# Attention in plain fp32 products, two heads at a time, with x loaded once and turned back on chip

## Chip, cores and metric

The kernel runs on the 8 cores of one Trainium2 chip. Every core gets all the weights and computes 64 of the 512 tokens; the cores don't talk to each other. The time is device microseconds of the slowest core. The engines are TensorE (PE, its weight loads PEld), VectorE (DVE), ScalarE (ACT), GpSimd (POOL) and SyncE (SP), whose queue issues the loads.

## The reference

One layer: RMSNorm, causal attention with a forget gate, its output projection and a residual add, RMSNorm, a gated feed-forward block and a residual add, and a last RMSNorm. Shapes are D = 2048, 512 tokens, 4 heads of 256, D_FF = 5632, all fp32.

```python
h = _rmsnorm(x, norm_mix)
proj = h @ w_in                       # queries, keys, values, and one gate logit per head
q = _heads(proj[..., :A]) * (HEAD_DIM ** -0.5)
k = _heads(proj[..., A:2 * A])
v = _heads(proj[..., 2 * A:3 * A])
cum = jnp.cumsum(jax.nn.log_sigmoid(f_logit), axis=1)
logits = q @ k.T + cum[:, :, t0:L, None] - cum[:, :, None, :L]
p = jax.nn.softmax(jnp.where(kpos <= t, logits, -jnp.inf), axis=-1)
x = x + _merge_heads(p @ v) @ w_out
h = _rmsnorm(x, norm_ffn)
x = x + (jax.nn.silu(h @ w_gate) * (h @ w_up)) @ w_down
return _rmsnorm(x, final_norm)
```

## The kernel before

**No core computes keys or values of all tokens.** For its 64 tokens a core computes queries and multiplies them with the transposed key weights, head by head, so that scores are products of a small matrix (128 rows of x's width by 64 tokens and head) with x itself. In the same way the softmax weights are multiplied with x first (`weigh`), and the result with the value weights (`value`). x is needed in two layouts for this: transposed, with D on the partitions (`xT`, four tiles), for gates and scores, and in natural order, with tokens on the partitions (`x`, four tiles), for the weighted products.

**Tiles and slots.** Weights and x come as tiles of 1 MiB (128 partitions by 2048 fp32) in the order of the list `LOADS`: the four tiles of xT, the eight of the query weights, the eight of the key weights, then in turn one tile of x and two of the value weights, then the output projection (8), gate and up (88), down (44). All go through one queue, SP's, at most three in flight (`WINDOW`). They land in a ring of 17 slots (`SLOTS`); which load takes whose slot is fixed by `placed` from the estimates in `freed_at`, and SP waits in program order until the tile there before is used (`until_used`: the semaphore `unit_used` counts half tiles that TensorE has used, `s_lo` the pieces of x that are split).

**Order on TensorE.** First 16 gate products (4 columns wide) as the tiles of xT land. Then queries of all four heads, two products side by side on the two 64-column halves of the array (`products`), with the sums of squares for both norms in between. Then for each of the eight key tiles (heads 0 and 1 or heads 2 and 3, and a quarter of D): `keys`, a copy by ScalarE, four transposes (`turn_k`), and the scores of earlier quarters for both pairs of heads. Then softmax of each pair, the weights turned, and 16 blocks of `weigh` and `value`. What follows, output projection, feed-forward block and last norm, has no part in the change.

**Split products.** Scores, decay and weighted products are done in three short-format products (fp32r): each operand is split into a high part (`xs_hi`, `qk_hi`, copied by ScalarE) and a rest (`xs_lo` by GpSimd, `qk_lo` by VectorE), and high x high, low x high and high x low are summed. `stream_hi` and `stream_lo` split 32 pieces of x, four buffers ahead.

Of the kernel before, what the change touches and what calls it, by code (L numbers as in the profile page):

```python
# [6 lines left out]
F32R = mybir.dt.float32r  # L7
ALU = mybir.AluOpType
ACT = mybir.ActivationFunctionType

# [27 lines left out]
K_TILES = (V0 - K0) // 2  # L38

SLOTS = 17  # L40
HELD = 4
STREAM = 4
COLS = 3 * ND + ND * H + H


BEHIND = 3

LAST = 4
# [5 lines left out]
LOADS = [("xT", j) for j in range(HELD)] + [("w", n) for n in range(V0 // 2)]  # L54
for q in range(HELD):
    LOADS += [("x", q), ("w", V0 // 2 + 2 * q), ("w", V0 // 2 + 2 * q + 1)]
LOADS += [("w", n) for n in range(O0 // 2, TILES)]


def freed_at(load):  # L60

    kind, n = load
    if kind == "xT":
        return K0 // 2 + 2 * n + BEHIND + 1.5
    if kind == "x":
        return V0 // 2 + 2 * n + 1.5
    return n + (BEHIND if n >= V0 // 2 else 0)
# [19 lines left out]
def fox_layer(nc, x_by_quarter, x_turned, x_own, cols, masks, weights, out):  # L87
    with ExitStack() as ctx:
# [6 lines left out]
        def f32(ap):  # L95
            return ap.bitcast(F32)

# [5 lines left out]
        with nc.sbuf_tensor("xT_squares", [P, ND, S], F32) as xT_squares:  # L103
            pass

        xs_hi = sb("xs_hi", [P, STREAM, BANK], F32R)
        xs_lo = sb("xs_lo", [P, STREAM, BANK], F32R)

        qk_hi = sb("qk_hi", [P, 2, PER_CHUNK, H * TOK], F32R)
        qk_lo = sb("qk_lo", [P, 2, PER_CHUNK, H * TOK], F32R)  # L110
# [7 lines left out]

        with nc.sbuf_tensor("between_h", [P, 2, S], F32) as between_h:
            pass  # L120
# [4 lines left out]
        later = sb("later", [P, S + (NS - 1) * P], F32R)  # L125
# [5 lines left out]
        gate_w = sb("gate_w", [P, ND, H])  # L131
# [23 lines left out]
        decay_hi, decay_lo = qk_hi[:, 1, :, :], qk_lo[:, 1, :, :]  # L155
        x_root_row, seen_0 = between_h[:, 0, :], between_h[:, 1, :]
        seen = (seen_0, bound)

        k_gain = [wide[:, pair * BANK:(pair + 1) * BANK].rearrange("p (k m) -> p k m", m=P) for pair in range(2)]

        probs = squares.rearrange("p (m s) -> p m s", s=S)
        pT = (qk_hi[:, 0, :, :], qk_lo[:, 0, :, :])
# [4 lines left out]

        def x_of(k):
            x_quarter = raw[:, SLOT["x", k // PER_CHUNK], :].rearrange("p (j d) -> p j d", d=BANK)
            return x_quarter[:, :, k % PER_CHUNK * P:(k % PER_CHUNK + 1) * P]  # L170

        def as_x(ap, i):
            return ap if i < ND else ap.rearrange("p (j d) -> p j d", d=P)
# [19 lines left out]
        def half(b):  # L193
# [9 lines left out]
        O_ROWS, OT = (4, 5), (6, 7)  # L203
        DOWN = (6, 7)
# [5 lines left out]
        const_set = sem("const_set")  # L210
# [7 lines left out]
        s_hi, s_lo, s_used = sem("s_hi"), sem("s_lo"), sem("s_used")  # L218
        gate_done, gate_taken, gate_turned = sem("gate_done"), sem("gate_taken"), sem("gate_turned")
        decayed, seen_set = sem("decayed"), sem("seen_set")  # L220
        gate_v, gate_s, decay_h, decay_l = sem("gate_v"), sem("gate_s"), sem("decay_h"), sem("decay_l")
        q_taken, q_folded, q_ready = sem("q_taken"), sem("q_folded"), sem("q_ready")
        k_taken, k_turned, k_gained, k_hi, k_lo = (
            sem(n) for n in ("k_taken", "k_turned", "k_gained", "k_hi", "k_lo"))
        first_scored, rooted, min_ready = sem("first_scored"), sem("rooted"), sem("min_ready")
        exp_done, inv_ready, p_ready = sem("exp_done"), sem("inv_ready"), sem("p_ready")
        p_turned, pt_hi, pt_lo = sem("p_turned"), sem("pt_hi"), sem("pt_lo")
# [10 lines left out]
        def _(sp):  # L238
            def until_used(load):
                kind, n = load  # L240
                if kind == "w":
                    sp.wait_ge(unit_used, 2 * n + 2)
                elif kind == "xT":

                    sp.wait_ge(s_lo, PER_CHUNK * (n + 1))
                else:
                    sp.wait_ge(s_lo, ND + PER_CHUNK * (n + 1))
# [3 lines left out]
            for at, load in enumerate(LOADS):  # L251
                kind, n = load
                if load == ("w", 0):
                    sp.dma_start(masks_sb[:], masks).then_inc(masks_in, 16)
# [9 lines left out]
                elif kind == "x":  # L264
                    sp.dma_start(raw[:, slot, :], x_by_quarter[n]).then_inc(slot_in[slot], 16)
# [11 lines left out]
        def _(pool):  # L277
# [4 lines left out]
            nc.gpsimd.memset(f32(later[:]), 1.0).then_inc(const_set, 1)  # L282
            pool.wait_ge(const_set, 5)
# [4 lines left out]
            pool.wait_ge(const_set, 7)  # L288
            nc.gpsimd.affine_select(out=fold[:], in_=fold[:], compare_op=ALU.not_equal, fill=1.0, base=-TOK,
                                    pattern=[[-1, TOK]], channel_multiplier=1).then_inc(const_set, 1)  # L290
            nc.gpsimd.affine_select(out=later[:], in_=f32(later[:]), compare_op=ALU.is_gt, fill=0.0,
# [8 lines left out]

            def stream_lo(i):
                k = i % ND
                pool.wait_ge(s_hi, i + 1)
                x_part = xT_of(k) if i < ND else x_of(k)
                hi_part, lo_part = (as_x(t[:, i % STREAM, :], i) for t in (xs_hi, xs_lo))
                nc.gpsimd.tensor_tensor(out=lo_part, in0=x_part, in1=f32(hi_part), op=ALU.subtract).then_inc(s_lo, 1)  # L306
# [13 lines left out]

            pool.wait_ge(x_mean_ready, 1)
            nc.gpsimd.tensor_tensor(out=x_root[:], in0=x_mean[:], in1=minus_half[:].broadcast_to([P, NS]),
                                    op=ALU.pow).then_inc(x_rooted, 1)
            norm_root(0)

            for i in range(2 * ND):
                stream_lo(i)
# [8 lines left out]
        def _(act):  # L336
# [9 lines left out]
            def square_xT(j):  # L346
# [5 lines left out]
            def stream_hi(i):  # L352
                k = i % ND
                if i >= STREAM:
                    act.wait_ge(s_used, i - STREAM + 1)
# [16 lines left out]
            def take_k(m):  # L372
                act.wait_ge(unit_used, K0 + 2 * m + 2)

                if m >= 2:
                    act.wait_ge(k_turned, m - 1)
# [641 lines left out]
```

## Time and profile before

| | us |
|---|---|
| median of the runs shown (2: 556.15 and 565.05) | 560.6 |
| profiled execution, its own time | 557.9 |
| its span (slowest core; the others 552.0 to 555.5) | 556.2 |
| TensorE busy in the span | 439.0 (79%) |
| bytes moved by the transfers | 182.2 MB, mean 328 GB/s |

The span runs from the first to the last instruction; 1.7 us of the execution lie around it. A time in a row is counted from the start of the span. A busy TensorE is not one at its peak, and idle time of an engine that is not the bound costs nothing.

### The profile page before, as it was taken

To read this page: it belongs to the slowest core of one execution; us is meant where nothing else is said; L and a number is where in the kernel's file an instruction comes from. 1 tells how busy PE (TensorE), PEld (TensorE's weight loads), DVE (VectorE), ACT (ScalarE), POOL (GpSimd) and SP (SyncE) were. 2 spreads that over 40 slices of the span, in tenths; PEclk is the share of its full clock that TensorE was granted. 3 is DMA by queue.
4 is the path that set the end of the run, shared out by engine and by line. 5 is a ranking of instruction groups with operands and counts; after the bars stand their busy time and mean duration, and the time that the engine had idled before them with its cause. 6 is when DMAs were issued, how large, how long until landed. Compare 5 with 4: busy or idle time off the path is not lost.

```text
span 556.2 us, 5174 instructions; the slowest of 8 cores (552.0 to 556.2 us)
## 1 busy us (share of the span) xinstructions
PE 439.0 (79%) x2132; PEld 188.5 (34%) x2132; DVE 44.4 (8%) x72; ACT 85.5 (15%) x150; POOL 57.2 (10%) x61
## 2 busy tenths in 40 slices
PE   2999999799999999967776767666775676676765
PEld 0253556577554444322222222222221221221212
DVE  0602423300000000000000000000000000000001
ACT  3303435433112111000000000000010000000001
POOL 3010466444010000000000000000000000000000
PEclk9999999699999999998999999999999999999997
DMA  8999999999999999999999999999999999999992
GB/s 237 328 323 343 331 336 338 338 332 332 333 332 339 341 339 337 339 345 338 339 338 341 344 334 344 326 338 339 338 338 340 339 331 336 341 339 339 333 318 85
DMA packets 25944, 182.20 MB, mean 328 GB/s; under 512 B 3008, under 2 KB 3520, under 8 KB 4032
## 3 DMA queue, kind: packets, MB, share of 16 engines
q1 hardware_dynamic: 25632, 181.61, 97.2%
q8 instruction: 17, 0.28, 0.2%
q10 hardware_dynamic: 288, 0.26, 0.1%
q14 instruction: 7, 0.06, 0.0%
HBM read 181.33 MB, written 0.52 MB: 327 GB/s over the span
## 4 chain that ended last, share of the span: by engine, by line
DMA 66%; PE 29%; ACT 2%; POOL 2%; issue 1%; DVE 1%; SPq 0%; DVEq 0%
DMA raw<-weights 64%; PE ps L685 12%; PE ps L854 5%; PE ps L864 3%; PE ps L771 2%; DMA raw<-x_turned 2%; PE ps L691 2%; POOL xs_lo L306 2%; PE ps L807 1%; PE ps L811 1%; PE ps L809 1%; PE ps L697 1%; PE ps L794 0%; ACT xs_hi L359 0%; PE ps L782 0%
## 5 line engine op out<-in xcount | busy, mean ns | idle before, releaser
L685 PE MATMUL ps<-raw,h_stat 128*64 128x512 f32 x768 | 183.1, 606 | 51.9 <-DMA raw<-weights 50.8
L685 PE MATMUL ps<-raw,aT 128*64 128x512 f32 x352 | 86.7, 614 | 43.3 <-DMA raw<-weights 42.6
L685 PEld LDWEIGHTS ps<-raw,h_stat 128*64 128x64 f32 x768 | 50.1, 137 | 159.6 <-issue 76.2
L685 PEld LDWEIGHTS ps<-raw,aT 128*64 128x64 f32 x352 | 23.0, 138 | 101.8 <-DMA raw<-weights 52.1
L306 POOL TENSOR_TENSOR xs_lo<-raw,xs_hi 128x512 fp32r<-128x512 f32 x32 | 44.7, 1414 | 53.8 <-ACT xs_hi L359 53.8
L474 ACT ACTIVATE rows<-ps,root 128x512 f32<-128x512 f32 x22 | 15.1, 687 | 188.5 <-PE ps L685 188.5
L312 POOL TENSOR_TENSOR wide<-res,cols_sb 128x256 f32<-128x256 f32 x4 | 2.5, 613 | 370.5 <-DVE res L557 338.4
L691 PEld LDWEIGHTS ps<-fold,rows 128*128 128x128 f32 x232 | 28.1, 191 | 23.5 <-issue 22.7
L691 PE MATMUL ps<-fold,rows 128*128 128x64 f32 x232 | 32.1, 281 | 0.0
L713 PE MATMUL ps<-raw,gate_w 128*4 128x512 f32 x32 | 16.0, 663 | 9.9 <-DMA raw<-x_turned 9.9
L656 DVE TENSOR_TENSOR aT<-ps,wide 128x256 f32<-128x256 f32 x11 | 4.7, 425 | 233.4 <-PE ps L691 233.4
L359 ACT ACTIVATE xs_hi<-raw 128x512 fp32r<-128x512 f32 x32 | 19.3, 623 | 5.7 <-PE ps L811 5.6
L864 PE MATMUL ps<-raw,ph 128*64 128x256 f32 x128 | 17.4, 396 | 0.0
L499 ACT ACTIVATE rows<-ps 128x512 f32<-128x512 f32 x3 | 1.8, 597 | 89.9 <-PE ps L685 89.9
L771 PE MATMUL ps<-raw,e_stat 128*64 128x512 f32 x64 | 15.5, 605 | 0.1
L685 PE MATMUL ps<-raw,e_stat 128*64 128x512 f32 x64 | 14.6, 599 | 0.3 <-ACT e_stat L456 0.3
L807 PE MATMUL ps<-xs_hi,qk_hi 128*128 128x512 f32 x32 | 13.3, 417 | 0.8 <-POOL xs_lo L306 0.6
L854 PE MATMUL ps<-qk_hi,xs_hi 128*128 128x256 f32 x64 | 12.6, 323 | 0.9 <-ACT qk_hi L396 0.9
L557 DVE TENSOR_TENSOR res<-ps,res 128x256 f32<-128x256 f32 x7 | 3.0, 425 | 120.3 <-PE ps L691 120.3
L811 PE MATMUL ps<-xs_hi,qk_lo 128*128 128x512 f32 x32 | 12.5, 392 | 0.0
L809 PE MATMUL ps<-xs_lo,qk_hi 128*128 128x512 f32 x32 | 12.5, 392 | 0.0
L405 ACT ACTIVATE ph<-ps,cols_sb 128x256 f32<-128x256 f32 x16 | 7.6, 474 | 29.6 <-PE ps L854 29.6
(107 smaller groups left out, 239.3 us busy)
## 6 DMA issues: line engine op xcount, KB each, us to landing
raw<-weights SPq DMA_DIRECT2D x163, 1024.0 KB, 9.3
raw<-x_turned SPq DMA_DIRECT2D x4, 1024.0 KB, 10.3
raw<-x_by_quarter SPq DMA_DIRECT2D x4, 1024.0 KB, 9.3
raw<-weights SPq DMA_DIRECT2D x2, 512.0 KB, 8.0
res<-x_own SPq DMA_DIRECT2D x1, 512.0 KB, 5.6
masks_sb<-masks SPq DMA_DIRECT2D x1, 384.0 KB, 11.2
out<-wide SPq DMA_DIRECT2D x2, 128.0 KB, 2.0
out<-wide ACTq DMA_DIRECT2D x2, 128.0 KB, 1.9
```

Source lines behind the costliest of these rows:

```text
L306: nc.gpsimd.tensor_tensor(out=lo_part, in0=x_part, in1=f32(hi_part), op=ALU.subtract).then_inc(s_lo, 1)
L359: nc.scalar.activation(as_x(xs_hi[:, i % STREAM, :], i), xT_of(k) if i < ND else x_of(k), ACT.Copy).then_inc(s_hi, 1)
L474: nc.scalar.activation(rows[:, part, :], ps[:, 2 * (j % 2) + part, :], ACT.Copy, scale=root[:, 1:2]).then_inc(gu_taken, 1)
L685: ins = nc.tensor.matmul(ps[half(b), bank, :], stat[:, first + b, :], block_of(u, b, BANK), start=start, stop=stop, skip_group_check=True)
L691: ins = nc.tensor.matmul(out(n), source[:, n * P:(n + 1) * P], fold[:], start=True, stop=True)
L713: ins = nc.tensor.matmul(ps[0:H, GATE, :], gate_w[:, k, :], xT_of(k), start=k == 0, stop=k == ND - 1)
L771: ins = nc.tensor.matmul(ps[half(b), ROWS[m % 2], :], e_stat[:, 4 * pair + 2 * b + e, :], block_of(K0 + 2 * m + b, e, BANK), start=e == 0, ...
L807: nc.tensor.matmul(ps[:, SCORE[m], :], qk_hi[:, c % 2, n, cut], xs_hi[:, i % STREAM, :], start=k == 0, stop=False, skip_group_check=True)
L809: nc.tensor.matmul(ps[:, SCORE[m], :], qk_hi[:, c % 2, n, cut], xs_lo[:, i % STREAM, :], start=False, stop=False, skip_group_check=True)
L811: ins = nc.tensor.matmul(ps[:, SCORE[m], :], qk_lo[:, c % 2, n, cut], xs_hi[:, i % STREAM, :], start=False, stop=k == ND - 1, skip_group_c ...
L854: ins = nc.tensor.matmul(ps[:, PH[k % 2], 0:H * TOK], x_part[:, i % STREAM, j * P:(j + 1) * P], p_part[:, j, :], start=j == 0 and x_part i ...
L864: ins = nc.tensor.matmul(ps[half(h % 2), O_ROWS[h // 2], 0:HD], ph[:, k % 4, h * TOK:(h + 1) * TOK], block_of(V0 + k, h, HD), start=k == 0 ...
```

## The change

The products of scores, decay and weights become single fp32 products; all splitting and its buffers go. The natural-order tiles of x are no longer loaded: each block of 128 columns is turned back from xT by four transposes on TensorE (`turn_x`) and copied by VectorE into one of four buffers (`take_x`). Therefore the slots of xT are held until then. The work is ordered as ten jobs (`JOBS`): queries of heads 0 and 1, then their four key tiles with the scores, then the same for heads 2 and 3. The tiles of xT are loaded between the first pair's key tiles. The gate weights stand padded to 32 columns, and each of four blocks goes to another 32-column part of the array and of the bank; a 4-column selector sums the four afterwards. Squares of x are taken block by block. The ring has 18 slots.

```diff
-SLOTS = 17
+SLOTS = 18
 HELD = 4
-STREAM = 4
+GROUP = 32
+TURNED = 4
...
-LOADS = [("xT", j) for j in range(HELD)] + [("w", n) for n in range(V0 // 2)]
-for q in range(HELD):
-    LOADS += [("x", q), ("w", V0 // 2 + 2 * q), ("w", V0 // 2 + 2 * q + 1)]
-LOADS += [("w", n) for n in range(O0 // 2, TILES)]
+JOBS = [(kind, pair, c) for pair in range(2) for kind, c in [("q", 0)] + [("k", c) for c in range(CHUNKS)]]
...
+def loads():
+    order = []
+    for job in JOBS:
+        order += [("w", n) for n in JOB_TILES[job]]
+        if job[:2] == ("k", 0):
+            order.append(("xT", job[2]))
+    return order + [("w", n) for n in range(V0 // 2, TILES)]
...
 def freed_at(load):
     kind, n = load
     if kind == "xT":
-        return K0 // 2 + 2 * n + BEHIND + 1.5
-    if kind == "x":
-        return V0 // 2 + 2 * n + 1.5
-    return n + (BEHIND if n >= V0 // 2 else 0)
+        return 88 + 11 * n
+    if n < V0 // 2:
+        return 10 + 3.5 * RANK[load]
+    if n < O0 // 2:
+        return 85 + 5.8 * (n - V0 // 2 + 1)
+    return 133 + 1.8 * (n - O0 // 2)
...
                 if kind == "w":
-                    sp.wait_ge(unit_used, 2 * n + 2)
-                elif kind == "xT":
-                    sp.wait_ge(s_lo, PER_CHUNK * (n + 1))
+                    sp.wait_ge(unit_used, 2 * RANK[load] + 2)
                 else:
-                    sp.wait_ge(s_lo, ND + PER_CHUNK * (n + 1))
+                    sp.wait_ge(x_back, PER_CHUNK * (n + 1))
...
-                if load == ("w", 0):
+                if load == ("w", PER_CHUNK):
                     sp.dma_start(masks_sb[:], masks).then_inc(masks_in, 16)
...
+            def take_x(k):
+                dve.wait_ge(x_back, k + 1)
+                if k >= TURNED:
+                    dve.wait_ge(weighed, k - TURNED + 1)
+                nc.vector.tensor_copy(xb[:, k % TURNED, :], ps[:, X_BACK[k % 2], :]).then_inc(x_taken, 1)
...
+            scores_rooted(1)
+            minimum(1)
+            take_x(0)
+            weights_of(1)
+            for k in range(1, ND):
+                take_x(k)
...
+            def gate_rows(t):
+                load = ("xT", t)
+                pe.wait_ge(slot_in[SLOT[load]], 16 * LANDINGS[load])
                 for k in range(t * PER_CHUNK, (t + 1) * PER_CHUNK):
-                    ins = nc.tensor.matmul(ps[0:H, GATE, :], gate_w[:, k, :], xT_of(k),
-                                           start=k == 0, stop=k == ND - 1)
+                    first = k % PER_CHUNK * GROUP
+                    ins = nc.tensor.matmul(ps[first:first + GROUP, GATE, :], gate_w[:, k, :], xT_of(k),
+                                           start=t == 0, stop=t == HELD - 1, skip_group_check=True)
...
+            def score(pair, first, end):
+                for k in range(first, end):
+                    k_job = pair * CHUNKS + k // PER_CHUNK
+                    pe.wait_ge(k_ready, k_job + 1)
+                    nc.tensor.matmul(ps[:, SCORE[pair], :], qk[:, k_job % 2, k % PER_CHUNK, :], xT_of(k),
+                                     start=k == 0, stop=k == ND - 1).then_inc(scored, 1)
...
+            for i in range(8):
+                query(0, i)
+                if i >= 4:
+                    sum_squares(0, NORM, i - 4)
+            fold_q(0)
+            keys(1)
+            turn_k(1)
+            gate_rows(0)
+            score(0, 0, 2)
+            keys(2)
...
+            score(1, 10, 12)
+            turn_p(0)
+            score(1, 12, 16)
...
+            def turn_x(k):
+                if k < 2:
+                    pe.wait_ge(rows_taken, len(JOBS) - 1 + k)
+                else:
+                    pe.wait_ge(x_taken, k - 1)
+                for j in range(NS):
+                    ins = nc.tensor.transpose(ps[:, X_BACK[k % 2], j * P:(j + 1) * P], xT_of(k)[:, j * P:(j + 1) * P],
+                                              ident[:])
+                ins.then_inc(x_back, 1)
+            for k in range(TURNED):
+                turn_x(k)
+            turn_p(1)
...
             def weigh(k):
+                pe.wait_ge(x_taken, k + 1)
...
+                for j in range(NS):
+                    ins = nc.tensor.matmul(ps[:, PH[k % 2], 0:H * TOK], xb[:, k % TURNED, j * P:(j + 1) * P],
+                                           pT[:, j, :], start=j == 0, stop=j == NS - 1)
+                ins.then_inc(weighed, 1)
...
             for k in range(ND):
                 if k + 1 < ND:
                     weigh(k + 1)
+                if k + TURNED < ND:
+                    turn_x(k + TURNED)
                 value(k)
```

How the order of instructions moves is seen at three places. In these rows a line number comes first (of the kernel in question), then the operation with result and operands, its size, how often it stands there, and the semaphores it waits for. On TensorE, in the middle of the key tiles, before:

```order
L771 MATMUL ps<-raw,e_stat 64x512 [waits slot_in16,k_taken,q_ready]
L771 MATMUL ps<-raw,e_stat 64x512 x3
L782 MATMUL ps<-ident,rows 128x128 [waits k_gained,k_taken]
L782 MATMUL ps<-ident,rows 128x128 x3
L807 MATMUL ps<-xs_hi,qk_hi 128x512 [waits s_lo,s_hi,k_lo]
L809 MATMUL ps<-xs_lo,qk_hi 128x512
L811 MATMUL ps<-xs_hi,qk_lo 128x512
```

and now, with `qk` for the keys' product with the query rows and `raw` for the tile of xT:

```order
L781 MATMUL ps<-raw,qk 128x512 [waits k_ready] x2
L744 MATMUL ps<-raw,e_stat 64x512 [waits slot_in8,rows_taken,q_ready]
L744 MATMUL ps<-raw,e_stat 64x512 x3
L781 MATMUL ps<-raw,qk 128x512 [waits k_ready] x2
L760 MATMUL ps<-ident,rows 128x128 [waits k_ready,rows_taken]
L760 MATMUL ps<-ident,rows 128x128 x3
L689 MATMUL ps<-raw,gate_w 32x512 [waits slot_in9]
L689 MATMUL ps<-raw,gate_w 32x512 x3
```

Three score products have become one, read straight from the tile; a key tile is followed by the scores of one pair alone, and the gate products have moved here from the start. On TensorE, one block of the weighted products, before:

```order
L854 MATMUL ps<-qk_hi,xs_hi 128x256 [waits ph_ready,s_lo,s_hi]
L854 MATMUL ps<-qk_hi,xs_hi 128x256 x3
L854 MATMUL ps<-qk_hi,xs_lo 128x256 x4
L854 MATMUL ps<-qk_lo,xs_hi 128x256 x4
L864 MATMUL ps<-raw,ph 64x256 [waits slot_in9,ph_ready]
L864 MATMUL ps<-raw,ph 64x256 x3
```

and now, where `xb` is the turned block of x:

```order
L875 MATMUL ps<-pT,xb 128x256 [waits ph_ready,x_taken]
L875 MATMUL ps<-pT,xb 128x256 x3
L859 MATMUL ps<-ident,raw 128x128 [waits x_taken]
L859 MATMUL ps<-ident,raw 128x128 x3
L884 MATMUL ps<-raw,ph 64x256 [waits slot_in3,ph_ready]
L884 MATMUL ps<-raw,ph 64x256 x3
```

Twelve products became four, and four transposes of xT joined them. On SP, the loads that take slots released late, now (a `slot_in` wait is that for the load three places earlier):

```order
L262 DMA raw<-weights 128x2048 [waits slot_in1,unit_used]
L262 DMA raw<-weights 128x2048 [waits slot_in5,x_back]
L262 DMA raw<-weights 128x2048 [waits slot_in2,unit_used]
L262 DMA raw<-weights 128x2048 [waits slot_in3,unit_used]
L262 DMA raw<-weights 128x2048 [waits slot_in7,x_back]
```

Slots of xT are released by its transposes (`x_back`), between those that the value products release; before, these loads waited for `s_lo` and `unit_used`.

## Rows read from the trace of the kernel before

**Rows 1.** The page, 40 equal slices: share of the DMA engines in tenths, and rate.

```profile
DMA  8999999999999999999999999999999999999992
GB/s 237 328 323 343 331 336 338 338 332 332 333 332 339 341 339 337 339 345 338 339 338 341 344 334 344 326 338 339 338 338 340 339 331 336 341 339 339 333 318 85
```

**Rows 2.** One long stretch: busy time of each engine, PE clock, DMA share, GB/s.

```profile
26.00:543.00 517.00, 415.32 (x2068) 182.08 (x2066) 32.86 (x59) 73.47 (x135) 51.12 (x42) 0.99 1.00 337
```

**Rows 3.** What the issuing queue waited for: us in total, times, longest us.

```profile
SPq L260 <- DMA raw<-weights: 411.7, 151, 4.0
...
SPq L267 <- PE ps L685: 2.2, 8, 0.4
```

**Rows 4.** The chain that ended last: start us, us, what.

```profile
55.78 2.58 PE ps L794 x16
...
60.28 0.60 ACT rows L377
...
222.16 3.44 PE ps L685 x15
225.59 8.81 DMA raw<-weights
...
543.08 5.37 PE ps L685 x16
```

**Rows 5.** Timeline of the gate products: start us, us, engine, what.

```profile
9.92 15.98 PE L713 MATMUL ps<-raw,gate_w 128*4 128x512 f32 x32 [9.92 <-DMA raw<-x_turned]
...
14.59 0.09 PEld L713 LDWEIGHTS ps<-raw,gate_w 128*4 128x4 f32 x1 [0.34 <-issue]
15.02 0.09 PEld L713 LDWEIGHTS ps<-raw,gate_w 128*4 128x4 f32 x1 [0.34 <-issue]
```

**Rows 6.** Timeline of weight loads on two halves, in the feed-forward block.

```profile
190.36 0.14 PEld L685 LDWEIGHTS ps<-raw,h_stat 128*64 128x64 f32 x2 [0.28 <-issue]
190.79 0.14 PEld L685 LDWEIGHTS ps<-raw,h_stat 128*64 128x64 f32 x2 [0.28 <-issue]
```

**Rows 7.** Timeline of score products.

```profile
74.60 0.40 PE L807 MATMUL ps<-xs_hi,qk_hi 128*128 128x512 f32 x1
74.84 0.39 PE L809 MATMUL ps<-xs_lo,qk_hi 128*128 128x512 f32 x1
```

**Rows 8.** Timeline of PE from the last score to the last value product.

```profile
96.97 0.39 PE L811 MATMUL ps<-xs_hi,qk_lo 128*128 128x512 f32 x1
100.06 1.12 PE L836 MATMUL ps<-ident,squares_ring 128*128 128x128 f32 x4 [2.70 <-DVE squares_ring L638]
...
103.75 1.19 PE L854 MATMUL ps<-qk_hi,xs_hi 128*128 128x256 f32 x4 [0.89 <-ACT qk_hi L396]
...
110.42 0.74 PE L854 MATMUL ps<-qk_hi,xs_hi 128*128 128x256 f32 x4
...
112.05 1.08 PE L864 MATMUL ps<-raw,ph 128*64 128x256 f32 x8
113.07 0.74 PE L854 MATMUL ps<-qk_hi,xs_hi 128*128 128x256 f32 x4
...
146.28 1.95 PE L864 MATMUL ps<-raw,ph 128*64 128x256 f32 x16
```

**Rows 9.** Timeline of softmax of the second pair: minimum, exponents, weights.

```profile
98.12 1.01 DVE L632 CUSTOM_DVE_ANT_0 squares_ring<-squares_ring,masks_sb 128x512 f32<-128x512 f32 x1
...
99.22 0.70 ACT L391 ACTIVATE squares_ring<-squares_ring,negmax 128x512 f32<-128x512 f32 x1
...
100.25 1.44 DVE L638 SCALAR_TENSOR_TENSOR squares_ring<-squares_ring,rinv,between_h 128x512 f32<-128x512 f32 x1
```

**Rows 10.** Issues: KB each, median us from issue to landing.

```profile
out<-wide SPq DMA_DIRECT2D x2, 128.0 KB, 2.0
```

**Rows 11.** The gap in the attention stage, columns as in rows 2.

```profile
101.00:104.00 3.00, 1.54 (x6) 1.00 (x6) 1.85 (x3) 1.19 (x2) 1.82 (x2) 0.50 1.01 360
```

More of the change, by code:

```diff
@@ L153, in fox_layer @@
         up_to_own = masks_sb[:, S:].rearrange("p (j t) -> p j t", t=TOK)
[L155 to L162, printed above, removed]
+        x_squares = seen_0[:]
+        seen = (seen_0[:], bound)
+        squared_x = squares.rearrange("p (m s) -> p m s", s=S)
         silu = [wide[:, i * 256:(i + 1) * 256] for i in range(2)]
@@ L409, in _ @@
                 square(0, c)
-            for j in range(HELD):
-                square_xT(j)
             def softplus():
@@ L789, in decay @@
+                pe.wait_ge(const_set, 10)
                 pe.wait_ge(root_taken, 1)
+                gates = squares.rearrange("p (j m) -> p j m", j=NS)
                 for m in range(2):
                     for j in reversed(range(NS)):
[L792 to L797 removed]
@@ L833, in _ @@
-            for m in range(2):
+                        first, width = (NS - 1 - j) * P, (j + 1) * P
+                        ins = nc.tensor.matmul(ps[:, DECAY[m], 0:width], gates[:, j, m * P:(m + 1) * P],
+                                               later[:, first:first + width], start=j == NS - 1, stop=j == 0,
+                                               skip_group_check=True)
+                    ins.then_inc(decayed, 1)
+            def score(pair, first, end):
[4 more added lines that the diff above has]
+                                     start=k == 0, stop=k == ND - 1).then_inc(scored, 1)
@@ new lines, in queries @@
+            def queries(r, first, end):
+                for i in range(first, end):
+                    query(r, i)
+            for i in range(8):
[8 more added lines that the diff above has]
+            keys(2)
+            score(0, 2, 4)
+            turn_k(2)
+            gate_rows(1)
+            score(0, 4, 6)
@@ new lines, in _ @@
+            keys(3)
+            score(0, 6, 8)
+            turn_k(3)
+            gate_rows(2)
+            score(0, 8, 10)
+            keys(4)
+            score(0, 10, 12)
+            turn_k(4)
+            gate_rows(3)
+            queries(5, 0, 1)
+            score(0, 12, 14)
+            queries(5, 1, 3)
+            score(0, 14, 16)
+            sum_x()
+            queries(5, 3, 5)
+            turn_gates()
+            spread_x_root()
+            queries(5, 5, 8)
+            fold_q(5)
```

428 lines of the change are left out of this document (175 added, 253 removed).

## Prediction

> **What bounds the kernel now.** I read four views, in this order. First the page's slices: the DMA row stands at 9 in every slice but the first and the last, and the rate is the same from end to end [rows 1]. In the long stretch from 26 to 543 us the transfers move 337 GB/s at a full share, whatever the engines do [rows 2]. A tile of 1 MiB (1.049 MB) thus costs 3.11 us, wherever in the program it is used. Second, what the issuing queue waits for: 411.7 us for the transfer three places earlier, and only 2.2 us in eight short waits for a slot that TensorE had not yet released [rows 3]. So the stream of tiles is never held up by the ring: it is the bound, not an answer to one. Third, the chain of waits. Up to 222 us TensorE lags behind the landed tiles and works without waiting for them; from 225.59 us it waits for each tile, and the end is the last tile at 543.08 us with 13.1 us of work behind it [rows 4]. That lag costs nothing, as long as no tile must wait for a slot. Fourth, the attention stage in detail [rows 5 to 11], since there the change decides how large the lag gets.
>
> The profiled run took 557.9 us, of which 556.2 are the span; the sum below starts from 557.9. The median shown is 560.6, of two runs of 556.2 and 565.1, so a difference of under 2% (11 us) is hardly to be told from none here.
>
> **What is removed: four tiles.** The second copy of x (four tiles, in natural order) is no longer loaded. At 3.11 us each that is 12.4 us off the stream [rows 2]. Everything else that is loaded stays, and the masks only move. If the ring never holds the stream up, the time is 557.9 - 12.4 = 545.5 us, whatever the engines do. So the question is when TensorE releases slots.
>
> **When a slot is needed.** The changed kernel has 18 slots and 168 loads. Twenty loads come before the values (16 weight tiles, 4 of x), eight tiles are values. When the last value product is done, at a time T, 28 slots have been released in all, so loads 0 to 45 can have been issued and no more. Unhindered, load 0 lands at 9.9 us as the first tile does now [rows 5], the masks (384 KB) take 1.2 us, and load 45 would begin at 9.9 + 1.2 + 44 x 3.11 = 147.9 us. A transfer of 128 KB lands 2.0 us after its issue [rows 10]; without the 0.4 us for its bytes that leaves 1.6 us. So the stream stands still if T is later than 146.3, and each us beyond is a us of the kernel, as the stream has no reserve to make it up. Now T is 148.2 us [rows 8] with 17 slots and 32 loads up to the values, so it is load 48 that takes the last value slot, at 9.9 + 1.2 + 47 x 3.11 = 157.3 us: 7.5 us to spare, and nothing waits. The slots of x, released by `x_back`, are wanted by loads 34, 37, 40 and 43, in between those of the values, and are released ahead of their neighbours.
>
> **T, step by step.** TensorE is busy nearly all the time from 9.92 us to the last score product at 97.2, so its work can be added up.
> - Gates: 16 products of 512 columns. Each has two records 0.43 us apart once the engine is at 2.4 GHz, 0.86 us a product, and all of them took 15.98 us with the slow first ones [rows 5]. The change puts four of them, 32 columns of the array each, into four parts of one bank. Two products in the two 64-column halves run side by side now: two weight loads every 0.43 us [rows 6]. I take four side by side, 1.0 us for each quarter of x with its change of shape: 4.0 in all, -12.0. Upper bound one after another: 13.8, -2.2.
> - Scores: 96 products of the short float format at 0.23 us [rows 7], 22.1 us, become 32 in fp32. No row shows an fp32 product 128 wide with 512 columns; the nearest is the gate product, and as it streams the same columns I take its 0.86 plus 0.1 for each change of shape: 28.0, +5.9. Lower bound, as if one record did: 13.8.
> - Decay: 2.58 us now for 16 products [rows 4]; 8 fp32 products with 2560 columns in all at 0.86 per 512: 4.3, +1.7. Turning the first weights, 0.6, now comes ahead of the last scores: +0.6.
> - The start: now all gates run first and the query tiles are there when they are wanted. In the changed order the first four tiles are paced by the stream, 3.11 us for 1.72 us of products (four times 0.43 [rows 6]): two idle gaps before the norm sums fill them, +2.7.
> - Two handovers instead of overlapped ones: query rows copied, folded, copied again, keys, copied, turned. Each passes three copies, two of a whole bank at 0.60 [rows 4] and one of half its size, with nothing else for TensorE to do: 2.2 us with their starts, twice, less about 1.4 that stands there now: +3.
> The last score product ends at 97.2 - 12.0 + 5.9 + 1.7 + 0.6 + 2.7 + 3 = 99.1 us.
>
> From there to the first weighted product it is 6.6 us now (97.2 to 103.75 [rows 8]): rooting, minimum (1.01), exponents (0.70 and the sum), weights (1.44) [rows 9]. The changed order has the same chain without the splitting, but on VectorE two copies of turned x stand in it and on TensorE the fourth turn of x, which waits for the second of those copies, stands ahead of the turned weights: +0.7 +0.6 against about -1.1 saved. I take 6.8: 105.9 us.
>
> Then 16 blocks. Now a block takes 2.65 us (110.42 to 113.07), 1.01 of it value products, the rest 12 short-format products [rows 8]. Afterwards the weighted product is 4 fp32 products of 256 columns at 0.43, 1.72 with 0.1 for the change of shape, the value products stay at 1.01, and 12 of the 16 blocks carry 4 transposes, 0.6 us. That last price is half of what four transposes take at half clock, 1.12 [rows 8]. Sum 16 x 2.83 + 12 x 0.6 = 52.5. VectorE's copy of a turned block and ScalarE's scaling lie beside it, at one each a block.
>
> The clock: in the gap after 97 us it stands at 0.50, 1.2 GHz [rows 11], and the first two weighted products and one value product take 6.67 us (103.75 to 110.42) instead of the 4.3 that full clock gives (2 x 1.64 + 1.01) [rows 8]; the turns of the weights ahead of that run slow too. The changed kernel has a like gap with a few transposes in it. I add 3 us for the half clock, more than 2.4 as its fp32 products are longer; none is the other bound.
>
> T = 105.9 + 52.5 + 3 = 161.4 us, 15.1 later than the stream allows; the next load needs the first tile of the output projection, some 0.5 later still. Loss 15.6 against gain 12.4: 557.9 + 3.2 = **561.1 us**. With the clock up it would be 558.
>
> After T nothing more is lost: a tile of the projections takes TensorE 1.72 us of products and a share of a fold, under the 3.11 of the stream, so the lag shrinks, as it does now until 225 us [rows 4]. The tail of 13.1 us behind the last tile is untouched.
>
> Two rules of the Trainium skill bear on this. On the gates, the row shows two halves side by side and nothing of four. "TensorEngine Tiling (Array Packing)", section Theoretical Speedup, promises up to four times for a left side of at most 32; by it the gates cost the 4.0 us taken, by the pessimistic bound 13.8. On the clock, the row shows 0.50 in the gap. "TensorE: Matmul & The Clock Gate", Part 1, calls the throttled state the default that activity releases; by it the same gap would cost the 3 us again, while a clock held up by the transposes would give 558. The trace agrees with it.
>
> **The rivals.**
> 1. *The ring never runs dry.* If a 128-wide fp32 product costs one record (0.43) instead of two, scores save 14 us and the weighted products 13.8; T is then about 134, under 146.3, and the whole 12.4 us are kept: 545.5 us. Less of it, or several of my waits missing together, gives something between 546 and 553. For it: the transposes here are fp32 too and show one record each; against it: every fp32 product proper, in each shape, shows two.
> 2. *The gates don't run four wide.* If the 32-column products follow one another, they cost 13.8 instead of 4.0, all of it on the path, since TensorE has no idle time there to absorb it; T is 171.2 and the time 570.9, slower than before. It decides against the change from T = 158.2, at which gain and loss cancel, and by over 2% from T = 169.4. For it: no row shows more than two products at once; against it: the halves overlap fully.
> 3. *The copy saved is paid back almost exactly* (my forecast without the half clock, 558): inside the forecast's own range.
>
> **How the numbers follow.** Forecast, stream held up by 10 to 20 us, 555 to 567 us: 0.62. Rival 1 in full 0.09, in part 0.10. Rival 2, 0.12. Other waits that I don't see, beyond 567: 0.07. The predicted time is 561.0. The 8-in-10 range takes in the partial form of rival 1 and rival 2 at its computed time: 549 to 571. Faster by over 2% (under 546.7) is rival 1 in full and a piece of its partial form: 0.14. Slower by over 2% (over 569.1) is rival 2 and part of the last case: 0.17. Within 2%: 0.69.
>
> **What would show it.** In the profile after, the slices between about 115 and 170 us show the DMA row below 9 and the rate under 300 GB/s, and the issuing queue waits for TensorE and for the turned x, some 15 us in all beyond the cover. The last value product ends near 161 us. The score products are two records each, 0.43 apart. A quarter's gates take about 1 us. TensorE catches up with the tiles only after 250 us. The last tile lands near 546 us. If the DMA row stays at 9 throughout, rival 1 holds and I have mispriced fp32 or the waits; if a quarter's gates take over 3 us, it is rival 2. What would make the prediction wrong beyond these is a latency between a slot's release and flowing data other than 1.6 us.

## The result, and the profile after

The changed kernel is slower, by less than 2% and clear of the noise: 565.3 us, median of 11 runs, against 560.3 us for the kernel before (10 runs). The ratio is 1.0136, with a 95% interval of 1.010 to 1.0173. A second set on another chip gave 1.0149 (1.0122 to 1.0176). The forecast was 561.0 us, 3.1 more than the profiled run of before, with a range of 549 to 571; the profiled run of after took 564.65 us with a span of 562.6, 6.4 more than the span before. The ratio compares undisturbed runs alone, without one of the eleven (586.9 us) and the four slowest of the ten before (564.1 to 565.6), and so is larger than that of the medians.

The page's slices, share of the DMA engines and rate, answer [rows 1]:

```profile
DMA  7999999946669999999999999999999999999992
GB/s 227 322 336 342 320 343 343 335 144 247 241 231 285 333 347 341 341 347 337 323 342 343 344 345 342 326 339 345 344 342 348 331 331 338 338 344 342 346 344 96
```

Before, the stream never pauses. Now it is thin in five slices, from 112 to 183 us. Two stretches (busy times of PE, PEld, DVE, ACT and POOL, then PE clock, DMA share, GB/s) say how much that is, against [rows 2]:

```profile
110.00:170.00 60.00, 57.26 (x326) 40.26 (x328) 11.95 (x19) 9.19 (x21) 0.00 (x0) 0.97 0.62 220
...
175.00:545.00 370.00, 286.63 (x1350) 103.38 (x1351) 7.80 (x19) 28.56 (x51) 4.83 (x8) 1.00 1.00 339
```

In 60 us it moved 220 GB/s in place of 337: as much as 39.2 us of full rate would, so 20.8 us were lost. Four tiles fewer save 12.4 us, so the last tile should come 8.4 us later. It comes 8.2 later, at 551.26 us against 543.08 [rows 4]:

```profile
551.26 3.68 PE ps L657 x16
```

Elsewhere the stream is no faster than before. From 170 us to the last tile, first before, then after:

```profile
170.00:543.10 373.10, 278.13 (x1285) 97.11 (x1284) 6.53 (x16) 25.70 (x44) 2.99 (x5) 1.00 1.00 338
```

```profile
170.00:551.30 381.30, 294.77 (x1390) 106.11 (x1386) 7.80 (x19) 29.16 (x52) 4.83 (x8) 1.00 0.99 338
```

What is left of the span behind the last tile is 11.3 us, where it was 13.1. Its 16 products take 3.68 us and took 5.37, as the granted clock stood at 0.57 there before and stands at 1.00 now:

```profile
543.00:547.00 4.00, 3.92 (x12) 1.20 (x14) 0.00 (x0) 0.00 (x0) 0.00 (x0) 0.57 0.28 114
```

```profile
551.00:555.00 4.00, 3.65 (x16) 1.05 (x16) 0.00 (x0) 0.04 (x1) 0.00 (x0) 1.00 0.05 20
```

8.2 - 1.8 = 6.4 us, the difference of the spans.

What the issuing queue waited for (us in total, times, longest), against [rows 3]:

```profile
SPq L262 <- PE ps L884: 49.2, 8, 10.0
...
SPq L262 <- PE ps L657: 5.8, 8, 2.9
SPq L262 <- PE ps L859: 2.3, 1, 2.3
```

L884 is the value product: eight times the queue stood before a slot that held a value tile, 49.2 us in all where there was nothing of the kind before. I take it that part of each wait is covered by the two transfers still in flight, so that 49.2 us of waiting cost 20.8. The transposes (L859), which hold the slots of x, made it wait once.

The blocks of the attention stage, timeline of PE (start us, us), against [rows 8]:

```profile
113.75 5.38 PE L875 MATMUL ps<-pT,xb 128*128 128x256 f32 x16 [0.78 <-ACT pT L371]
118.96 0.60 PE L859 MATMUL ps<-ident,raw 128*128 128x128 f32 x4
119.49 1.08 PE L884 MATMUL ps<-raw,ph 128*64 128x256 f32 x8
120.51 1.99 PE L875 MATMUL ps<-pT,xb 128*128 128x256 f32 x8
122.34 0.60 PE L859 MATMUL ps<-ident,raw 128*128 128x128 f32 x4
122.87 1.08 PE L884 MATMUL ps<-raw,ph 128*64 128x256 f32 x8
...
165.43 1.95 PE L884 MATMUL ps<-raw,ph 128*64 128x256 f32 x16
```

A block takes 3.38 us (119.49 to 122.87) where it took 2.65, and the last value product ends at 167.4 us, not 148.2. TensorE is back level with the tiles at 252.72 us, not at 225.59:

```profile
252.72 9.20 DMA raw<-weights
```

The eight cores of this one run are an experiment of their own. They run the same program and differ in when they are done with the values:

| core | last value product ends, us | span, us |
|---|---|---|
| 5 | 161.6 | 557.4 |
| 1 | 162.4 | 557.5 |
| 6 | 163.1 | 558.4 |
| 3 | 163.9 | 560.3 |
| 4 | 164.6 | 560.8 |
| 0 | 165.9 | 561.0 |
| 2 | 166.3 | 562.3 |
| 7 | 167.4 | 562.6 |

A straight line through them has a slope of 0.98: a us later at the values is a us later at the end, some 395 us on. On another chip the same kernel gave a slope of 1.11. The kernel before is the counter-check: there the values end between 146.6 and 155.2 us on the eight cores, and the spans (552.0 to 556.2) don't follow (slope 0.12, correlation 0.22). The line doesn't show in every run, as the stream of each core also varies by itself: with 16 slots (below) the slope is 0.22.

### The profile page after: what moved, and what is told of

The parts are those of the page before. It is cut to its first block, busy times and chain, and to the rows that moved or that the text cites. A ratio compares the mean times of both kernels' runs of the same rounds, so it can differ in the third digit from the quotient of the medians.

```text
span 562.6 us, 5074 instructions; the slowest of 8 cores (557.4 to 562.6 us)
## 1 busy us (share of the span) xinstructions
PE 450.3 (80%) x2100; PEld 188.2 (33%) x2100; DVE 47.4 (8%) x89; ACT 64.5 (11%) x121; POOL 12.9 (2%) x30
## 4 chain that ended last, share of the span: by engine, by line
DMA 55%; PE 41%; ACT 1%; DVE 1%; issue 1%; SPq 0%; POOL 0%; DVEq 0%; ACTq 0%
DMA raw<-weights 55%; PE ps L657 15%; PE ps L875 6%; PE ps L781 5%; PE ps L744 3%; PE ps L884 3%; PE ps L663 3%; PE ps L669 1%; PE ps L859 1%; PE ps L760 1%; PE ps L689 1%; PE ps L772 1%; ACT rows L355 0%; ACT rows L358 0%; PE ps L677 0%
## 5 line engine op out<-in xcount | busy, mean ns | idle before, releaser
L663 PEld LDWEIGHTS ps<-fold,rows 128*128 128x128 f32 x248 | 30.8, 195 | 27.0 <-issue 22.7
L663 PE MATMUL ps<-fold,rows 128*128 128x64 f32 x248 | 35.1, 286 | 2.5 <-ACT rows L355 2.5
L875 PE MATMUL ps<-pT,xb 128*128 128x256 f32 x128 | 33.3, 407 | 0.8 <-ACT pT L371 0.8
L781 PE MATMUL ps<-raw,qk 128*128 128x512 f32 x64 | 32.0, 625 | 0.0
L875 PEld LDWEIGHTS ps<-pT,xb 128*128 128x128 f32 x128 | 24.2, 198 | 9.4 <-DVE xb L517 5.6
L744 PE MATMUL ps<-raw,e_stat 128*64 128x512 f32 x64 | 19.7, 745 | 0.9 <-ACT e_stat L362 0.9
L781 PEld LDWEIGHTS ps<-raw,qk 128*128 128x128 f32 x64 | 11.3, 196 | 18.8 <-issue 17.1
L884 PE MATMUL ps<-raw,ph 128*64 128x256 f32 x128 | 17.1, 391 | 0.0
L657 PE MATMUL ps<-raw,e_stat 128*64 128x512 f32 x64 | 14.6, 598 | 0.3 <-ACT e_stat L425 0.3
L517 DVE COPY xb<-ps 128x512 f32<-128x512 f32 x16 | 10.9, 690 | 36.0 <-PE ps L859 36.0
L859 PE MATMUL ps<-ident,raw 128*128 128x128 f32 x64 | 9.6, 274 | 2.4 <-DVE xb L517 2.4
L344 ACT ACTIVATE squares_ring<-raw 128x512 f32<-128x512 f32 x16 | 9.6, 626 | 8.2 <-DVE seen L536 6.9
```

The lines of the kernel that those rows point to most:

```text
L344: nc.scalar.activation(squared_x[:, k % 2, :], xT_of(k), ACT.Square).then_inc(xT_squared, 1)
L517: nc.vector.tensor_copy(xb[:, k % TURNED, :], ps[:, X_BACK[k % 2], :]).then_inc(x_taken, 1)
L657: ins = nc.tensor.matmul(ps[half(b), bank, :], stat[:, first + b, :], block_of(u, b, BANK), start=start, stop=stop, skip_group_check=True)
L663: ins = nc.tensor.matmul(out(n), source[:, n * P:(n + 1) * P], fold[:], start=True, stop=True)
L744: ins = nc.tensor.matmul(ps[half(b), bank, :], e_stat[:, 4 * pair + 2 * b + e, :], block_of(u + b, e, BANK), start=e == 0, stop=e == 1, sk ...
L781: nc.tensor.matmul(ps[:, SCORE[pair], :], qk[:, k_job % 2, k % PER_CHUNK, :], xT_of(k), start=k == 0, stop=k == ND - 1).then_inc(scored, 1)
```

## The experiments

The theory: the stream of tiles stands still from the time at which the ring is full until the value products release slots; each us of it is kept to the end; it is set by T, the end of the last value product, and by how many loads may go ahead of it. The rivals: the fp32 products or the new order cost time by themselves, elsewhere; the saved tiles give nothing; or the stall comes from something other than slots.

**Load x again, keep the rest of the change.** The natural-order tiles come back between the value tiles, and `weigh` reads them; no transposes.

```diff
+    for q in range(HELD):
+        order += [("x", q), ("w", V0 // 2 + 2 * q), ("w", V0 // 2 + 2 * q + 1)]
...
-                if k + TURNED < ND:
-                    turn_x(k + TURNED)
```

> The changed kernel with the four natural-order tiles of x loaded again, as before between the value tiles, and no transposes of x: the weighted products read them straight. fp32 products and the new order stay. Theory: TensorE saves 16 x 0.53 = 8.5 us of transposes and some 2.5 us of waits for their copies, T about 157; load 49 takes the last value slot and would begin at 9.9 + 1.2 + 48 x 3.11 = 160.4, so there is next to no stall, and the bytes are those of before: 557 to 560 us, ratio 1.0. Rival (fp32 products and the order cost the time by themselves): 565 or more.

Measured: 567.8 us on a chip where the kernel before took 566.8, ratio 1.0012 (0.9979 to 1.0045). The last value product ended between 156 and 160 us on the eight cores. The stretch that was thin is full (columns as above):

```profile
110.00:175.00 65.00, 64.26 (x336) 38.72 (x335) 1.70 (x4) 10.90 (x24) 1.23 (x2) 0.96 0.99 327
```

So fp32 products and the new order cost nothing by themselves that this interval shows: though T is some 10 us later than the 148.2 of before, the queue's waits for value products are down to 3.7 us in two, from 49.2 in eight.

**Load x once, keep the kernel before.** Split products, old order, no transposes; the weighted products take the transposed tiles, so their values are those of another layout.

```diff
-for q in range(HELD):
-    LOADS += [("x", q), ("w", V0 // 2 + 2 * q), ("w", V0 // 2 + 2 * q + 1)]
-LOADS += [("w", n) for n in range(O0 // 2, TILES)]
+LOADS += [("w", n) for n in range(V0 // 2, TILES)]
...
-                    sp.wait_ge(s_lo, PER_CHUNK * (n + 1))
+                    sp.wait_ge(s_lo, ND + PER_CHUNK * (n + 1))
```

> The kernel before with x loaded once: split products and order as before, the four natural-order tiles are not loaded, and the weighted products take the transposed tiles as they are (their values are those of another layout), whose slots are held until then. No transposes. Theory: 12.4 us of transfers less; the last value product stays at about 148.2 us, load 44 takes its slot and would begin at 9.9 + 1.2 + 43 x 3.11 = 144.8, so about 5 us of stall come back: 557.9 - 12.4 + 5 = about 550.5 us, ratio 0.987. Rival (tiles saved give nothing, as the stream is bound by something else): 558. Second rival (the ring has more reserve than I count): 545.5.

Measured: 559.4 us against 566.8, ratio 0.9882 (0.9836 to 0.9928), as expected (0.987). The values ended between 148 and 159 us. A part of the 12.4 us is lost even here, to waits for value products (L857) and for the split of the held x:

```profile
SPq L263 <- PE ps L857: 18.3, 7, 6.2
...
SPq L263 <- POOL xs_lo L302: 8.1, 3, 3.6
```

**Leave out half of the weighted products** of the changed kernel; two of the four blocks of tokens are not summed.

```diff
-                for j in range(NS):
+                for j in range(NS // 2):
```

> The changed kernel with two of the four weighted products of each block left out (half of the tokens are not summed). Theory: 32 products of 0.43 us fewer, 13.8 us, all before the last value product (167.4 us in the profile of the changed kernel); T moves to about 154 and the kernel gains most of that: 565 - 13 = about 552 us, ratio 0.99. Rival (after the ring's stall something else bounds, or the lost time lies elsewhere): 560 or more.

Measured: 558.1 us against 566.8, ratio 0.9849 (0.9791 to 0.9906); expected 0.99. The values ended between 148 and 152 us.

**Two slots fewer.**

```diff
-SLOTS = 18
+SLOTS = 16
```

> The changed kernel with 16 slots in the ring in place of 18; nothing else. Theory (the stream of tiles stands still until the value products release slots, and each us of that is a us of the kernel): with two slots fewer the loads that wait for the same release come two tiles earlier, so the stream stands still 2 x 3.11 = 6.2 us longer; about 571 us against 565 for the changed kernel, ratio to the kernel before about 1.025. Rival (the loss comes from fp32 products or a slower clock further on, not from the ring): no change, 565, since TensorE has 14 tiles of lag to live on and no product is touched.

Measured: 576.9 us against 566.8, ratio 1.019 (1.0151 to 1.0229). The size is under the 1.025 expected, and the interval meets that of the changed kernel (1.010 to 1.0173), which was taken on another chip; so by the time alone neither size nor sign is settled. The kernel before took 566.8 us on this chip and 556 to 560 on the others, and with x loaded again the stream moved 329 GB/s from 180 to 550 us. At that rate a tile takes 3.19 us, the sum of the prediction puts the limit of 16 slots at 143.4 us, and a T of 168 gives a ratio of about 1.02, an estimate made after the fact; how the unmodified change runs on this chip was not measured. TensorE is no later than in the changed kernel (values done between 163 and 168 us), and yet the stretch is thinner, 200 GB/s where the changed kernel moved 226 in the same 65 us:

```profile
110.00:175.00 65.00, 62.31 (x345) 42.38 (x344) 11.57 (x18) 9.59 (x20) 0.00 (x0) 0.95 0.59 200
```

**Gates one by one,** all in the same 32 columns.

```diff
-                    first = k % PER_CHUNK * GROUP
-                    ins = nc.tensor.matmul(ps[first:first + GROUP, GATE, :], gate_w[:, k, :], xT_of(k),
-                                           start=t == 0, stop=t == HELD - 1, skip_group_check=True)
+                    ins = nc.tensor.matmul(ps[0:GROUP, GATE, :], gate_w[:, k, :], xT_of(k),
+                                           start=k == 0, stop=k == ND - 1, skip_group_check=True)
```

> The changed kernel with all 16 gate products in the same 32 columns of the array and of the bank, one after another, in place of four side by side. Theory (a us more ahead of the last value product is a us of the kernel): a quarter's gates took 0.99 us in the changed kernel, side by side; four in turn cost 4 x 0.86 = 3.4; +9.8 us on T and on the kernel, 575 against 565, ratio 1.031. It is also the second rival of the prediction in the flesh. Rival (the side-by-side gates were serial already, or T is not what counts): 565.

Measured: 575.5 us against 557.3, ratio 1.0307 (1.026 to 1.0355), on the expected number. A quarter's gates, timeline of PE:

```profile
48.06 3.62 PE L688 MATMUL ps<-raw,gate_w 128*32 128x512 f32 x8
```

against 1.06 in the changed kernel. The values ended between 173 and 179 us, 11 later than in the changed kernel. The rival in which the four were serial already is out.

The following ran on one chip, where the kernel before took 556.3 us.

**The changed kernel again.**

> The changed kernel as it is, for comparison on the same chip with the three that follow. Every theory: a ratio of about 1.014 to the kernel before.

Measured: 565.0 us, ratio 1.0149 (1.0122 to 1.0176).

**Filled gaps.** Products of constants where TensorE waits.

```diff
+            def filler(n, bank):
+                for _ in range(n):
+                    nc.tensor.matmul(ps[:, bank, 0:256], ident[:], later[:, 0:256], start=True, stop=True,
+                                     skip_group_check=True)
...
+            filler(4, 1)
             fold_q(0)
+            filler(1, 1)
             keys(1)
+            filler(1, 1)
             turn_k(1)
```

> The changed kernel with products of constants, whose results nobody reads, put on TensorE where it waits: 5 of 256 columns ahead of the first queries, 4 ahead of the first fold, 1 or 2 at each of the other waits up to the first weighted product. They are extra work and take away no wait. Theory: half of what the last value product was later than forecast is the clock, which stood at half speed from about 26 to 37 us, 74 to 82 us and in the softmax gap; with the gaps filled it stays up, T comes some 6 to 9 us earlier and the kernel with it: 556 to 559 us against 565, ratio 1.0 to 1.003. Rival (the half clock is not set by these gaps, or the loss does not follow T): 565 or up to 3 us more for the extra products.

Measured: 559.8 us, ratio 1.0077 (1.0024 to 1.013); 4 us better than the change (the ratios differ by 0.72%, with an uncertainty nearly as large), less than the 6 to 9 expected. The stretches around the three gaps, of the changed kernel (after the five busy times: PE clock, DMA share, GB/s):

```profile
24.00:38.00 14.00, 11.16 (x42) 5.32 (x41) 2.65 (x6) 3.97 (x7) 0.56 (x1) 0.54 1.01 344
...
72.00:84.00 12.00, 10.05 (x37) 3.51 (x34) 2.09 (x3) 1.92 (x5) 0.00 (x0) 0.72 0.99 342
...
108.00:120.00 12.00, 8.80 (x46) 6.80 (x46) 5.16 (x10) 2.36 (x5) 0.00 (x0) 0.86 0.78 268
```

and with filled gaps:

```profile
24.00:38.00 14.00, 13.93 (x62) 8.95 (x61) 0.64 (x2) 2.71 (x5) 0.56 (x1) 0.70 1.01 345
...
72.00:84.00 12.00, 11.93 (x55) 5.43 (x52) 2.25 (x4) 2.91 (x6) 0.00 (x0) 1.00 1.00 345
...
108.00:120.00 12.00, 11.35 (x67) 8.41 (x66) 4.13 (x7) 2.02 (x4) 0.00 (x0) 1.00 0.66 228
```

The second and third gap are cured, here and on the other seven cores. The first is not on this core: there the clock had fallen ahead of the gap, during the sums of squares, and stayed low although TensorE was busy 13.93 of 14 us. On three cores it stood at 1.00 in this stretch, on the others between 0.70 and 0.88; in the changed kernel the eight have 0.51 to 0.76.

**Two slots more.** Small buffers share memory to make room.

```diff
-SLOTS = 18
+SLOTS = 20
...
+        x_root_row = halves
+        probs = squares.rearrange("p (m s) -> p m s", s=S)
+        pT = rows[:, :, :].rearrange("p a (b m) -> p (a b) m", m=H * TOK)
+        ph = wide[:].rearrange("p (a b) -> p a b", b=H * TOK)
```

> The changed kernel with 20 slots, made room for by letting small buffers share memory (turned weights with the key rows, the scaled products with a buffer of the output projection, two of the four turned blocks of x with the query operand). Theory: each slot more takes 3.11 us off the stall while one is left: 565 - 6.2 = about 559 us, ratio 1.003. Rival (not the ring): 565.

Measured: 559.8 us, ratio 1.0054 (1.0015 to 1.0094); 5.3 us better than the change, by the ratios, for 6.2 expected. The values ended between 163 and 166 us as in the changed kernel on the same chip (163 to 168): TensorE is no faster, only the stream is less often held. From 120 to 170 us, first the changed kernel, then this one:

```profile
120.00:170.00 50.00, 49.26 (x292) 34.01 (x290) 8.74 (x14) 7.41 (x16) 0.00 (x0) 1.00 0.59 213
```

```profile
120.00:170.00 50.00, 49.26 (x288) 32.81 (x288) 8.40 (x13) 7.50 (x16) 0.00 (x0) 1.00 0.75 250
```

**Both.**

> 20 slots and the filled gaps together. Theory: both act on the same stall of some 19 us and add up, 6.2 and 6 to 9: about 550 to 553 us, ratio 0.988, faster than both kernels. Rival (each acts on another thing, or one hides the other): no better than the better of the two alone, about 557.

Measured: 555.4 us, ratio 0.9986 (0.9958 to 1.0015). The gains over the change add up (0.72% + 0.95% = 1.67%, measured 1.63%), so neither hides the other. The expected 0.988 was too good, mostly because the filled gaps gave 4 us and not 6 to 9.

**Sums in the waits for the first tiles,** on another chip (the kernel before: 557.3 us).

```diff
             for i in range(8):
                 query(0, i)
-                if i >= 4:
-                    sum_squares(0, NORM, i - 4)
+                if i % 2:
+                    sum_squares(0, NORM, i // 2)
```

> The changed kernel with the four sums of squares of the own tokens moved into TensorE's waits for the first four tiles (after each tile's products, in place of after the last four half tiles). Theory: the two sums behind the first two tiles fill idle time, 1.8 us less on the path, and the stretch of sums with few columns gets shorter; T and the kernel earlier by 2 to 4 us, ratio 1.009. Rival (the squares are not ready in time, or the clock falls for other reasons): 0 to 1 us.

Measured: ratio 1.0108 (1.0055 to 1.0162), from two runs; some 2 us better than the change by its ratio on other chips, with an interval too wide to be sure of it by this alone.

**All together.**

> 20 slots, filled gaps, sums moved into the waits for the first tiles with one more filling product each, and 7 instead of 5 filling products ahead of the first tile. Theory: the combined kernel of before had its last value product at about 157 us against 153.2 that 20 slots allow; with the clock up from the start T comes 4 to 6 us earlier and the stall is all but gone: 546 to 549 us, ratio 0.983. Rival (something else than the ring holds the stream by then): 553 or more, ratio 0.994.

Measured: 551.2 us against 557.3, ratio 0.988 (0.9839 to 0.9921): faster than the kernel before, by 1.2%. The expected 546 to 549 was missed by 2 us. From 24 to 38 us the clock now stands at 1.00, on all eight cores:

```profile
24.00:38.00 14.00, 13.93 (x67) 6.10 (x66) 3.83 (x7) 5.60 (x10) 0.07 (x1) 1.00 1.00 336
```

The page's slices, and the last value products:

```profile
DMA  8999999999999999999999999999999999999991
GB/s 238 328 331 335 333 333 333 331 322 331 319 287 330 333 341 331 328 338 336 326 337 344 342 343 338 337 335 338 335 342 342 340 338 334 343 320 317 337 316 59
```

```profile
154.04 1.95 PE L906 MATMUL ps<-raw,wide 128*64 128x256 f32 x16
```

The values end at 156.0 us, 11.4 earlier than in the changed kernel, and the DMA row is back at 9 throughout. 20 slots allow 146.3 + 2 x 3.11 = 152.5, so about 3.5 us of stall are left; the rate dips to 287 in one slice. On the eight cores the values end within 1.0 us (155.7 to 156.7), and yet the spans go from 544.9 to 550.9: what is left of their spread is not T.

## Why the prediction was right, and where it was off

**The frame held.** The stream is the bound, the saved tiles are worth 12.4 us, and the ring turns TensorE's lag into lost time from a T near 146.3 us on. The thin slices came at 112 to 183 us, forecast at 115 to 170, the waits are for value products, and x loaded again or loaded once in the old kernel gave 1.0012 and 0.9882 where this arithmetic gives 1.0 and 0.987. The gates one by one gave 1.0307 for 1.031.

**Products.** The score products take two records each and 0.86 us, two of them 1.72; a block takes 3.38 us for 3.43 forecast; the decay 4.32 us for 4.3; a quarter's gates 0.99 for 1.0. The first rival (a 128-wide fp32 product at one record) fell with the first score product. The second, gates not four wide, fell too; made to happen, it cost what was written (10 us).

**The term that was mis-sized is the clock.** The forecast charged half speed once, 3 us at the softmax gap. The start of the changed kernel, timeline of PE:

```profile
27.22 1.97 PE L663 MATMUL ps<-fold,rows 128*128 128x64 f32 x8 [1.67 <-ACT rows L355]
29.67 3.68 PE L744 MATMUL ps<-raw,e_stat 128*64 128x512 f32 x8 [0.47 <-ACT e_stat L362]
34.04 1.12 PE L760 MATMUL ps<-ident,rows 128*128 128x128 f32 x4 [0.70 <-ACT rows L358]
35.09 1.94 PE L689 MATMUL ps<-raw,gate_w 128*32 128x512 f32 x8
36.96 2.88 PE L781 MATMUL ps<-raw,qk 128*128 128x512 f32 x4
39.76 1.94 PE L744 MATMUL ps<-raw,e_stat 128*64 128x512 f32 x8
...
43.45 0.60 PE L760 MATMUL ps<-ident,rows 128*128 128x128 f32 x4
43.98 1.06 PE L689 MATMUL ps<-raw,gate_w 128*32 128x512 f32 x8
44.98 1.98 PE L781 MATMUL ps<-raw,qk 128*128 128x512 f32 x4
```

The same instructions from 39.76 us on take half as long as those from 27.22 to 37 us: 1.94 against 3.68 for the keys, 0.60 against 1.12 for the turn, 1.06 against 1.94 for the gates. Summed over fold (1.0 too much), keys (1.8), turn (0.5), gates (0.9) and scores (0.9) that is 5.1 us. At the second handover it happens again:

```profile
75.73 3.14 PE L744 MATMUL ps<-raw,e_stat 128*64 128x512 f32 x8 [0.47 <-ACT e_stat L362]
79.56 1.12 PE L760 MATMUL ps<-ident,rows 128*128 128x128 f32 x4 [0.69 <-ACT rows L358]
80.61 3.18 PE L744 MATMUL ps<-raw,e_stat 128*64 128x512 f32 x8
```

another 1.2 + 0.5 + 1.2 = 2.9 us. The last score product ended at 107.9 us, forecast 99.1: 8.8 later, of which these are 8.0 and the later first tile (10.63 for 9.92) 0.7. The waits themselves, which I had priced at 3 us beyond what stands there before, came out as such. What the forecast missed is that a handover in which TensorE waits 1.67, 0.47 and 0.70 us costs more by the clock it loses than by the waiting. The wait alone need not be what lowers it: on this core and on core 2 the clock fell in the last sums of squares, just ahead of the first wait, which starts at 25.55 us:

```profile
25.00:25.50 0.50, 0.50 (x4) 0.46 (x3) 0.00 (x0) 0.00 (x0) 0.00 (x0) 0.63 0.83 279
```

At the softmax gap the half clock cost 1.7 us (5.38 for two weighted products, twice 1.83 at full speed), less than the 3 charged, and the gap itself 5.8 us (107.9 to 113.75) for 6.8. So T came 6.0 us late: +8.8 - 1.0 - 1.3 and half a us less for the blocks. That is core 7, the slowest. The forecast 161.4 was met by core 5 (161.6), and the mean granted clock from 10 to 120 us goes with T: 0.95 on core 5, 0.89 on cores 2 and 7, the two latest. With the gaps filled, T is between 157 and 163 us and the kernel 4 us faster.

**The sum then.** With the first tile 0.7 us later, the limit is 147.0. T = 167.4 is 20.4 over it, and 20.9 with the half a us to the next load; 20.8 were lost, where 15.6 had been forecast. So the last tile came at 551.3 us, 5 later than the forecast 546. The time missed by less than that, 3.7 us, because the tail, which the forecast called untouched, was 1.8 us shorter. That was luck: it is the clock at the last 16 products, which stood low on the slowest core before and high on the slowest core after. On the other cores of either run the tail is between 8.8 and 13.1 us, whatever the kernel.

**The latency.** The 1.6 us from a slot's release to flowing data was taken from a 128 KB transfer. 20.9 from the real T against 20.8 lost leaves it no visible error; no run measured it by itself.

The two rules of the Trainium skill: "TensorEngine Tiling (Array Packing)", Theoretical Speedup, promises up to four times for a left side of at most 32; the trace gives 3.62 us against 1.06, a factor of 3.4. "TensorE: Matmul & The Clock Gate", Part 1, calls the throttled state the default that activity releases. The trace agrees in the second and third gap, where the clock stayed up with TensorE kept busy; in the first it stood at 0.70 on core 7 though TensorE was busy 13.93 of 14 us.

## What to carry to other kernels

Where one stream of loads through a ring is the bound, fewer bytes pay only while the consumer releases slots in time: write down, for the latest release, which load takes that slot and when it could start, once before the change and once after; a reserve of 7.5 us was here turned into a deficit of 21. Do it for every core: by the same sum the other cores of the kernel before had between 0.5 and 9.1 us. The reserve can be bought in two places that add up, a slot (2.6 us each here, of a tile's 3.11) or a us of TensorE ahead of the release. When an order is cut into phases, charge each handover with its wait and with half clock on the work behind it, which here cost 8 us on the slowest core for 3 us of added waiting, and look at what runs just ahead of it.

## What was not expected of the hardware

- The clock fell to half in stretches in which TensorE was idle for no longer than 1.7 us at once (27.22 us and after; granted clock 0.54 from 24 to 38 us), after sums with one column each. With the same waits filled by products of 256 columns it stayed at 1.00 from 72 to 84 us.
- With the gaps filled, core 7 still had 0.70 from 24 to 38 us, busy 13.93 of 14 us with sums, queries and filling products; with the sums moved as well and more filling, all eight cores had 1.00.
- How long the clock stays low varies from core to core in one run: 0.54 on core 7 and 0.76 on core 6 between 24 and 38 us. With it vary the end of the values, by 5.8 us over the eight cores, and the span, by 5.2; with the clock at 1.00 everywhere the values ended within 1.0 us. A program that hangs on its lag is as slow as its unluckiest core.
- Eight records of four fp32 products on four 32-column parts of the array take 1.06 us, one after another 3.62.
